# A two-block network on one core: the first block's attention combined branch by branch, its output projection begun in pieces, and expert weights stored as 8 KB rows

## What was changed

The items of a query block go in the order bank 5's branch, `cmp`, bank 6's branch, and VectorE combines each branch when its items are done, so `ofree` counts 12 in a layer and each branch of the next block waits for its own bank. After the last item, the output projection's first tile is computed chunk by chunk: chunks 0 to 3 (banks 0 to 3), then the turn of the last combined tokens into bank 4, then chunks 5 to 7, then chunk 4. Its input (the first features of the other mixer) is split before the attention. The gate, up and down weights lie in memory so that each half's transfer reads 8 KB in one piece for each partition, where it read pieces of 2 KB (gate, up) and 4 KB (down).

```diff
             for qt in range(QT):
-                this = []
+                cmp, full = [], ([], [])
...
-                this[0]["first"] = qt
-                this[-1]["last"] = qt
+                for j, part in enumerate((full[0], cmp, full[1])):
+                    part[0]["first"] = max(3 * (qt - 1) + j + 1, 0) if qt else 0
+                    part[-1]["last"] = qt, j
+                this = full[0] + cmp + full[1]
...
-            items += [None, dict(kind="mix", mixn=QT, nb=4, src=mixtok, dst=mixT[:, 4:8, (QT - 1) * P:QT * P])]
+            items += [None, dict(kind="mix", mixn=QT, nb=4, src=mixtok, late=True,
+                                 dst=mixT[:, 4:8, (QT - 1) * P:QT * P])]
...
-                    src = {"G": w_gate, "U": w_up, "D": w_down}[w][e].rearrange("(k p) n -> p k n", p=P)
-                    n, lo = src.shape[1] // 2, LOADED[w] + 2048 * h
-                    sp.dma_start(arena[:, lo:lo + 2048].rearrange("p (k n) -> p k n", k=n), src[:, n * h:n * h + n, :]
-                                 ).then_inc(MS["w" + w][h], 16)
+                    src = {"G": w_gate, "U": w_up, "D": w_down}[w][e]
+                    lo = LOADED[w] + 2048 * h
+                    sp.dma_start(arena[:, lo:lo + 2048], src[:, 2048 * h:2048 * h + 2048]).then_inc(MS["w" + w][h], 16)
...
                 elif kind == "attention":
+                    stream(l, 0, nth("tile", l, T_WO - 1), mixT[:, 0, :], 1)
                     attend(l, NSA, nsa_combine)
...
-                    for k in range(8):
-                        stream(l, k, nth("tile", l, T_WO + k - 1), mixT[:, k, :])
+                    for k in range(1, 8):
+                        stream(l, k, nth("tile", l, T_WO + k - 1), mixT[:, k, :], (k + 1) % 2)
...
-            def nsa_combine(l, qt):
...
+            def nsa_combine(l, last):
+
+                qt, part = last
+                b, bank = ((1, 5), (0, 7), (2, 6))[part]
+                h = slice(8 * b, 8 * b + 8)
+                nc.vector.reciprocal(Rc[:, h], Lt[:, qt % 2, h]).then_inc(v_ch, 1)
                 v.wait_ge(v_ch, v_step())
+                nc.vector.tensor_tensor(Rc[:, h], Rc[:, h], gates[:, qt, :].rearrange("p (h b) -> p b h", b=3)[:, b, :],
+                                        ALU.mult).then_inc(v_ch, 1)
                 v.wait_ge(v_ch, v_step())
+                if part == 1 and qt == 0:
+
+                    nc.vector.tensor_scalar(Rc[:, h], Rc[:, h], valid0, None, ALU.mult).then_inc(v_ch, 1)
                     v.wait_ge(v_ch, v_step())
+                nc.vector.tensor_tensor(by_head(oa[:, min(part, 1), :], 64), by_head(PS[:, bank, :], 64),
+                                        Rc[:, h].unsqueeze(2).broadcast_to([P, 8, 64]), ALU.mult
+                                        ).then_inc(sems["ofree"], 1)
+                v.wait_ge(sems["ofree"], l * 12 + (3 * qt + part + 1))
+                if part == 1:
+                    nc.vector.tensor_tensor(oa[:, 0, :], oa[:, 0, :], oa[:, 1, :], ALU.add).then_inc(v_ch, 1)
+                    v.wait_ge(v_ch, v_step())
+                if part == 2:
+                    if qt:
+                        v.wait_ge(sems["mixtok"], nth("mixtok", l, qt))
+                    nc.vector.tensor_tensor(mixtok, oa[:, 0, :], oa[:, 1, :], ALU.add).then_inc(sems["mixtok"], 1)
...
                 elif kind == "wout":
                     pe.wait_ge(sems["hn"], nth("hn", l, 4))
                     pe.wait_ge(sems["p"], nth("p", l, EV["p"]))
+                    pe.wait_ge(sems["pt"], nth("pt", l, EV["pt"] - 1))
+                    kouter(l, T_WO, T_WO, 0, True, False, range(4), 1)
+                    turn_mix(l, NSA[-1])
+                    pe.wait_ge(sems["ofree"], nth("ofree", l, 12))
+                    kouter(l, T_WO, T_WO, 0, True, False, range(5, 8), 1)
                     pe.wait_ge(sems["pt"], nth("pt", l, EV["pt"]))
-                    pe.wait_ge(sems["ofree"], nth("ofree", l, 4))
-                    for k in range(8):
-                        kouter(l, T_WO + k, T_WO + k, k, k == 0, k == 7 and (l, 1))
+                    kouter(l, T_WO, T_WO, 0, True, False, (4,), 1).then_inc(sems["tile"], 1)
+                    for k in range(1, 8):
+                        kouter(l, T_WO + k, T_WO + k, k, False, k == 7 and (l, 1), buf=(k + 1) % 2)
...
+def expert_rows(w):
+
+    n = w.shape[1] // P
+    return np.ascontiguousarray(w.reshape(NEXP, n, P, -1).transpose(0, 2, 1, 3)).reshape(NEXP, P, 4096)
```

More of the change, by code:

```diff
@@ L112 @@
     sc=72, mx=72, p=72, tr=76, pt=76, pv=72,
-    ofree=4, mixtok=4,
+    ofree=12, mixtok=4,
     silu=FFC, act=FFC,
@@ L360, in nsa_items @@
                     pv = [(PS[:, 7, 256 * g:256 * g + 256], 0, VC[:, g].rearrange("p j d -> p (j d)"), True, True)]
-                    this.append(dict(kind="cmp", n=P, sc=sc, nb=1, pv=pv, L=Lt[:, qt % 2, 4 * g:4 * g + 4]))
+                    cmp.append(dict(kind="cmp", n=P, sc=sc, nb=1, pv=pv, L=Lt[:, qt % 2, 4 * g:4 * g + 4]))
                 for br in range(2):
@@ L369, in nsa_items @@
                               for kb in range(qt + 1)]
-                        this.append(dict(kind="full", n=n, sc=sc, nb=qt + 1, pv=pv,
-                                         L=Lt[:, qt % 2, 8 + 8 * br + h:9 + 8 * br + h]))
-                this[0]["first"] = qt
-                this[-1]["last"] = qt
+                        full[br].append(dict(kind="full", n=n, sc=sc, nb=qt + 1, pv=pv,
+                                             L=Lt[:, qt % 2, 8 + 8 * br + h:9 + 8 * br + h]))
+                for j, part in enumerate((full[0], cmp, full[1])):
+                    part[0]["first"] = max(3 * (qt - 1) + j + 1, 0) if qt else 0
+                    part[-1]["last"] = qt, j
+                this = full[0] + cmp + full[1]
                 mix = dict(kind="mix", mixn=qt, nb=4, src=mixtok,
@@ L1022, in low_parts, with stream @@
                                             ).then_inc(sems["xn"], 1)
-            def stream(l, k, tile, value):
+            def stream(l, k, tile, value, buf=None):
+                buf = k % 2 if buf is None else buf
                 v.wait_ge(sems["tile"], tile)
-                nc.vector.tensor_copy(xs[:, k % 2, 0, :], value).then_inc(v_ch, 1)
+                nc.vector.tensor_copy(xs[:, buf, 0, :], value).then_inc(v_ch, 1)
                 v.wait_ge(v_ch, v_step())
-                nc.vector.tensor_tensor(xs[:, k % 2, 1, :], value, xs[:, k % 2, 0, :], ALU.subtract
+                nc.vector.tensor_tensor(xs[:, buf, 1, :], value, xs[:, buf, 0, :], ALU.subtract
                                         ).then_inc(sems["xs"], 1)
@@ L1340, in residual @@
                     nc.vector.tensor_tensor(xT[:, c, :], xT[:, c, :], PS[:, c, :], ALU.add).then_inc(sems["h"], 1)
-            def nsa_combine(l, qt):
-                if qt:
-                    v.wait_ge(sems["mixtok"], nth("mixtok", l, qt))
-                nc.vector.reciprocal(Rc[:, :], Lt[:, qt % 2, :]).then_inc(v_ch, 1)
+            def nsa_combine(l, last):
[3 more added lines that the diff above has]
+                nc.vector.reciprocal(Rc[:, h], Lt[:, qt % 2, h]).then_inc(v_ch, 1)
@@ L1351, in nsa_combine @@
                 v.wait_ge(v_ch, v_step())
-                if qt == 0:
-                    nc.vector.tensor_scalar(Rc[:, 0:8], Rc[:, 0:8], valid0, None, ALU.mult).then_inc(v_ch, 1)
+                if part == 1 and qt == 0:
+                    nc.vector.tensor_scalar(Rc[:, h], Rc[:, h], valid0, None, ALU.mult).then_inc(v_ch, 1)
                     v.wait_ge(v_ch, v_step())
[L1357 to L1371, removed]
@@ L1372, in nsa_combine @@
-                ins.then_inc(sems["ofree"], 1)
-                v.wait_ge(sems["ofree"], l * 4 + (qt + 1))
-                nc.vector.tensor_tensor(mixtok, oa[:, 0, :], oa[:, 1, :], ALU.add).then_inc(sems["mixtok"], 1)
+                nc.vector.tensor_tensor(by_head(oa[:, min(part, 1), :], 64), by_head(PS[:, bank, :], 64),
+                                        Rc[:, h].unsqueeze(2).broadcast_to([P, 8, 64]), ALU.mult
+                                        ).then_inc(sems["ofree"], 1)
+                v.wait_ge(sems["ofree"], l * 12 + (3 * qt + part + 1))
@@ L2037, in square_sum, with kouter @@
                    ).then_inc(sems["sqsum"], 1)
-            def kouter(l, wait_t, t, k, first, last):
+            def kouter(l, wait_t, t, k, first, last, chunks=range(8), buf=None):
                 if wait_t is not None:
@@ L2044, in kouter @@
                     pe.wait_ge(sems["xs"], nth("xs", l, k + 1))
-                for c in range(8):
-                    ins = mm3(PS[:, c, :], weights(t, slice(c * P, c * P + P)),
-                              (xs[:, k % 2, 0, :], xs[:, k % 2, 1, :]),
+                buf = k % 2 if buf is None else buf
+                for c in chunks:
+                    ins = mm3(PS[:, c, :], weights(t, slice(c * P, c * P + P)), (xs[:, buf, 0, :], xs[:, buf, 1, :]),
                               start=first, stop=bool(last))
```

(18 more changed lines are left out.)

## The program it belongs to

```python
# first block, for each of 2 layers
xn = rms_norm(h, norm_mix[l])
... # projections; hgrn2_mixer gives 512 columns (o_hg), nsa_mixer 512 columns (o_nsa)
# nsa_mixer: 8 query heads of 64, three branches
o = gate[..., 0:1] * o_cmp + gate[..., 1:2] * o_slc + gate[..., 2:3] * o_swa
mix = concatenate([o_hg, o_nsa], axis=-1)
h = h + mix @ w_out[l]                      # 512x1024 @ 1024x1024
h = h + (silu(g_ff) * u_ff) @ w_ffn_out[l]  # after another norm
...
# second block, its last part: 32 experts, 2 for each token
hb = silu(xb @ w_gate[e]) * (xb @ w_up[e])  # 1024 -> 512, twice
y  = hb @ w_down[e]                         # 512 -> 1024
```

## Baseline

| what | before |
|---|---|
| device time, median of 3 | 3022.77 us (3019.64 to 3024.59) |
| profiled execution | 3024.13 us, span 3022.3 us |
| TensorE busy | 2797.1 us, 93% |
| VectorE busy | 1511.4 us, 50% |
| GpSimd busy | 1125.5 us, 37% |
| chain that ended last | TensorE 84%, VectorE 8%, DMA 1% |
| hardware queue q1 | 129232 packets, 360.23 MB |

### One profiled run, no edit

How to read it: one execution, slowest core, us unless ns; L and a number is a source line. 1 busy time by engine, 2 the same in 40 slices (tenths; PEclk the granted TensorE clock), 3 DMA queues, 4 the chain that set the end, 5 groups by cost and what they waited for, 6 DMA issues and landing times.

```text
span 3022.3 us, 37867 instructions
## 1 busy us (share of the span) xinstructions
PE 2797.1 (93%) x13002; PEld 2217.2 (73%) x13002; DVE 1511.4 (50%) x2054; ACT 957.4 (32%) x1468; POOL 1125.5 (37%) x768
## 2 busy tenths in 40 slices
PE   6989889999998988989999999999898699999995
PEld 4768766887867777768887787776676488888884
DVE  4772653001345844640003343025654599999996
ACT  4322321111023214311110121112102477777875
POOL 4652005665757710036666654530151011111110
PEclk9999899999999999999999999979996899999997
DMA  3212002332322111013333222310022299999995
GB/s 130 63 35 91 1 9 76 97 97 89 92 70 77 49 57 42 1 56 93 95 97 112 85 79 89 98 49 1 22 84 91 87 349 357 362 362 368 368 362 198
DMA packets 139717, 373.33 MB, mean 124 GB/s; under 512 B 15440, under 2 KB 15568, under 8 KB 139472
## 3 DMA queue, kind: packets, MB, share of 16 engines
q1 hardware_dynamic: 129232, 360.23, 35.2%
q0 software_dynamic: 9504, 8.42, 0.9%
q10 hardware_dynamic: 864, 3.15, 0.3%
HBM read 376.97 MB, written 20.97 MB: 132 GB/s over the span
## 4 chain that ended last, share of the span: by engine, by line
PE 84%; DVE 8%; issue 2%; POOL 2%; ACT 2%; DMA 1%; DVEq 0%; ACTq 0%; SPq 0%; POOLq 0%
PE PS L1740 19%; PE PS L1741 19%; PE PS L1742 19%; PE PS L2066 7%; PE PS L2091 4%; PE PS L1757 2%; PE PS L2082 2%; PE PS L2036 2%; PE PS L1854 2%; PE PS L1806 1%; PE PS L1760 1%; PE PS L2146 1%; POOL arena L576 1%; DVE xl L1021 1%; POOL arena L575 1%
## 5 line engine op out<-in xcount | busy, mean ns | idle before, releaser
L552 POOL TENSOR_SCALAR whi<-ring 128x1024 fp32r<-128x1024 f32 x260 | 290.9, 1119 | 1237.3 <-PE PS L1742 971.1
L555 POOL TENSOR_TENSOR wlo<-ring,whi 128x1024 fp32r<-128x1024 f32 x260 | 642.2, 2470 | 21.7
L1740 PE MATMUL PS<-xh,whi 128*128 128x512 f32 x1152 | 458.1, 398 | 15.1 <-POOL wlo L555 7.1
L1741 PE MATMUL PS<-xl,whi 128*128 128x512 f32 x1152 | 452.1, 392 | 0.0
L1742 PE MATMUL PS<-xh,wlo 128*128 128x512 f32 x1152 | 451.5, 392 | 0.0
L1503 DVE TENSOR_TENSOR arena_r<-arena,arena_r 128x1024 fp32r<-128x1024 f32 x256 | 297.6, 1220 | 11.3 <-ACT arena_r L929 11.0
L929 ACT ACTIVATE arena_r<-arena 128x1024 fp32r<-128x1024 f32 x256 | 253.3, 1055 | 68.5 <-DMA arena<-w_gate 68.1
L1740 PEld LDWEIGHTS PS<-xh,whi 128*128 128x128 f32 x1152 | 218.3, 190 | 65.6 <-issue 10.1
L1740 PE MATMUL PS<-xs,whi 128*128 128x512 f32 x560 | 237.1, 423 | 20.3 <-DVE xs L1029 11.5
L1741 PEld LDWEIGHTS PS<-xl,whi 128*128 128x128 f32 x1152 | 218.6, 190 | 47.2 <-issue 2.4
L1742 PEld LDWEIGHTS PS<-xh,wlo 128*128 128x128 f32 x1152 | 218.4, 190 | 46.2
(11 more groups left out here) (376 smaller groups left out, 5080.7 us busy)
## 6 DMA issues: line engine op xcount, KB each, us to landing
ring<-ring_w SPq DMA_DIRECT2D x280, 512.0 KB, 3.5
arena<-w_gate SPq DMA_DIRECT2D x64, 1024.0 KB, 7.6
arena<-w_up SPq DMA_DIRECT2D x64, 1024.0 KB, 7.7
arena<-w_down SPq DMA_DIRECT2D x64, 1024.0 KB
arena<-y_dram SPq DMA_DIRECT2D x8, 512.0 KB, 7.4
xT<-xT_in SPq DMA_DIRECT2D x1, 2048.0 KB, 8.5
out<-arena SPq DMA_DIRECT2D x4, 512.0 KB, 2.6
arena<-memT_in SPq DMA_DIRECT2D x1, 1024.0 KB, 7.5
```

Of the source, the lines that this page charges most:

```text
L552: nc.gpsimd.tensor_scalar(whi[:, t % 2, :], ring[:, t % RING, :], 1.0, 0.0, ALU.mult, ALU.add).then_inc(sems["whi"], 1)
L555: nc.gpsimd.tensor_tensor(wlo[:, t % RING, :], ring[:, t % RING, :], whi[:, t % 2, :], ALU.subtract).then_inc(sems["split"], 1)
L1740: mm(out, a[0], b[0], start=start, stop=False)
L1741: mm(out, a[0], b[1], start=False, stop=False)
```

## Timing with the edit

Faster: a run takes 1.3% less time than it did.

The changed kernel takes 2982.49 us (2975.19 to 2985.63, 4 runs) against 3021.2 us in four runs of the kernel before beside it: 38.7 us or 1.3% less, ratio 0.9872 with a 95% interval of 0.9847 to 0.9898. The prediction was 2991 us, between 2979 and 3003.

What follows compares the result with a forecast made beforehand. The prediction took TensorE to bound the kernel in all three places changed, waiting only at seams. Its sum was 3022.8 - 30 (two layers) - 1.5 (rows) = 2991 us, 8 times in 10 between 2979 and 3003.

Steps and rivals of the forecast that it cites:

- Each layer's attention: In each layer's attention, three TensorE waits for VectorE at query blocks, 9.2 us together, go; 7 us counted per layer.
- The term given back: In the first two query blocks, VectorE's bursts can delay copies the value products need; 2 us taken back per layer.
- The seam into the output projection: From last value product to output matmuls: 12 matmuls run while VectorE finishes a branch; first tile ends 8 us earlier.
- Two layers give 30 us: Both layers' attention and output projection start: 2 x (7 + 8) = 30 us gained.
- Longer rows: Expert weights: no gain while TensorE is busy; wait for the last down weights, 4.16 us, may shorten 1 to 2 us.
- No term for the granted clock: In code the change doesn't touch, the prediction counted no gain from the granted clock.
- the forecast 31.5 us: Whole kernel: 30 us from the two layers and 1.5 us from the expert rows, taken off 3022.8 us.

## Afterwards

### Why the prediction was right in its time and wrong in three of its terms

The main cause of the gain is that TensorE no longer stands idle at the seams of the first block's two attentions, the places where it had to wait for VectorE between two pieces of work. In such a layer it waited 15.4 us in five waits (9.1 us at three query blocks, 4.2 us before the last turn, 2.1 us before the first output matmul); now it waits 5.1 us. The stage from the start of the attention to the next norm went from 190.1 to 177.5 and 177.8 us in the two layers, with TensorE's idle time in it down from 17.2 to 7.0 us in the first. Either half alone brings a part: with the branches' order and combine alone the kernel took 3003.9 us, with the early output chunks alone 2993.6 us, for 3021 us before.

The idle time acted in two ways: by its own length, and by the granted clock. Before, 30.7 us of such a stage ran at 1.2 GHz, now 17.1 us; the stretches behind the waits, 20.4 us in the first layer, are gone. With before's waits all kept and only filled by matmuls that nobody reads, the kernel took 3005.1 us, 16 us less than before, and those stretches ran at the full clock. The Trainium skill says of this gate ("TensorE: Matmul & The Clock Gate", section "What's actually happening") that the low clock is the default, and activity releases it. The filled waits agree: those stretches, at 0.50 of the clock before, have 0.99 to 1.00 in them.

Over whole executions the two ways are about equally large. A straight line of time over mean granted clock, through 114 executions of eight kernels, has 2.5 us for 0.001 of clock. At equal mean clock the changed kernel lies 15.1 us under before. The 14 executions with both halves of the change, under either layout of the weights, average 33.7 us less than before, at a mean clock of 0.9557 for 0.9485: the clock goes with some 18 us of this. The kernel with filled waits lies at before's time when compared at equal clock, so all of its 16 us came with the clock.

Within a stage the share is only an estimate. A microsecond at the low clock cost unlike amounts: in the second block identical code took 537.5 us with 75.1 us at the low clock, 523.0 us with 34.1 us (0.35 us for each) and 529.5 us with 58.0 us (0.47); the cross attention took 82.1 and 67.9 us with 47.8 and 6.8 us (0.35); and the stage with filled waits became 1.6 us shorter with 6.8 us less (0.24). By these, 13.6 us less at the low clock are worth 3 to 6 us of a stage's 12.6 us, and the waits the other 6 to 9 us; for both layers that is 12 to 19 us, and the comparison at equal clock gave 15.1 us. The same page of the Trainium skill, in its section "HAM oscillation — how this bites in real kernels", charges half of the throttled time, by which 13.6 us would be an estimated 6.8 us; the measured 0.24 to 0.47 decide, in stages where TensorE also waits for others.

Point by point:

- *Each layer's attention: three waits of 9.2 us go, 2 us come back as new ones, 7 us gained.* The waits went. The term given back was mis-sized: six waits of 5.1 us arose in the first layer, seven of 4.8 us in the second. From the start of the items to the last value product the first layer took 127.3 us before and 123.8 us after, 3.5 us less. The mechanism named was the right one: VectorE's bursts delay the copies of the short items. With each burst made 0.7 us longer the waits rose to 12.5 and 10.9 us and the whole gain was gone, 3024.9 us.
- *The seam into the output projection: 8 us a layer.* 9.1 us (62.8 us from the last value product to the norm before, 53.7 us after). Right, and a little more: the turn took 0.60 us at full clock, where I had taken its 1.1 us at the low one.
- *Two layers give 30 us.* They gave 25.0 us, 12.6 and 12.4 us.
- *Longer rows shorten the last wait by 1 to 2 us and do nothing else.* They did nothing for the time: the last down weights were ready 4.9 us after their issue with either layout, TensorE's wait stayed at 4.2 us, and with the rows alone the ratio to before was 1.0013 (0.9984 to 1.0042). That they buy nothing in the middle was right: TensorE was busy 140.00 of 140 us with both, at 366 and 367 GB/s. The Trainium skill gives about 358 GB/s as one core's share of the memory ("DMA: Bandwidth & Descriptors", section "Where 436 GB/s comes from"), which the trace passes slightly.
- *No term for the granted clock in code that the change doesn't touch.* This step was left out: 13.5 of the 38.5 us between the two spans lie there, 8.05 us in the second block before its cross attention, where 58.0 us at 1.2 GHz stand for 75.1 us.

So it is luck in part that the time fell into the range. Of the forecast 31.5 us the two layers gave 5.0 us less (by the first layer's lengths the attention 7 us less, the seam 2 us more) and the rows 1.5 us less, while the untouched code, for which nothing was counted, gave 13.5 us: together the 38.5 us between the spans. The measured 38.7 us is also at the favourable end: the changed kernel with the old weight layout, whose stages have the same lengths to 0.3 us, took 2992.6 us in ten runs.

What stays open is why the clock in the untouched stages comes out otherwise. Up to its cross attention the second block took 537.4 to 537.7 us in four of the profiled executions: of the kernel before, of it with the new rows alone, of it with filled waits, and of the changed kernel with longer bursts. It took 523.0 to 535.9 us in the four others, of the changed kernel and of it with one of its parts put back. But executions of one kernel also spread over 37 us, and each kernel was profiled once. No run held the start of the second block at a chosen moment.

### What to carry to other kernels

Work that another engine does at a seam can cost TensorE more than the wait: here, in each layer, the clock fell at two of the three waits at query blocks and at the last seam. Independent matmuls put into the seam can pay twice. When such work is cut into parts and spread over short pipelined items, price each part against the slack of one item, for here 0.7 us more in each of 24 bursts cost as much as the whole change had brought.

When single executions vary by more than the effect, compare them at equal mean granted clock, and compare stages: that separated a 15 us effect from 37 us of spread. Keep the plain medians beside it, as a change can work through the clock itself: the filled waits gained 16 us that this comparison doesn't show.

### What was not expected of the hardware

- Matmuls without use, put into five waits of a layer, made the kernel faster by its median 16 us against 50 runs of before (ratio 0.9929, 0.9903 to 0.9955). In the profiled execution only 3.2 us of the 9.9 us gained lie in the filled stages (190.1 to 188.5 us, twice); 5.3 us lie between the two stages, in code that is before's (666.6 to 661.4 us).
- The same cross attention took 82.1 us with 47.8 us at 1.2 GHz, and 67.9 us with 6.8 us, in two kernels, the one before and the one with the branches' order and combine alone, that ahead of it differ only in the first block. Each is a single execution.
- A gate transfer of 1 MB landed in 6.7 us with 8 KB rows for 7.6 us with 2 KB pieces, and the packets fell from 129232 to 71888, at the same 366 to 367 GB/s. Over all eight traces it was 6.7 to 7.3 us with the rows and 7.4 to 7.6 us without.
